# Delta rule: key tiles meet keys and the unit matrix in one product, state products and query products share loads

## The edit

Keys, a copy of the unit matrix (`eye`), the state `S`, queries and values move into one buffer `cS`, and `beside(a, b)` reads two tiles of 128 columns of it as one moving operand of 256. In slot 13 each key tile is loaded once and multiplied with itself and with `eye`: its product and its turn land side by side, and slot 14 has no product any more. In the scan, the second token tile's key is multiplied with `S` and the queries together, and its query with `eye` and `S` together. The first token tile keeps a key-query product and a transpose of its own. Evictions read half banks, ScalarE squares the turned queries in two places, and the sums' load and the decay (`SUMS`, `DECAY`) start two slots and one slot later.

```diff
-DECAY = range(5, 9)
+SUMS, DECAY = 4, range(6, 10)
...
+        def beside(a, b):
+
+            return cS[:, a:a + 2 * (b - a)].rearrange("p (w r) -> p w r", w=2)[:, :, 0:P]
...
+        W4 = [b[:, :].rearrange("p (u w d) -> p u w d", u=2, w=2) for b in B]
...
                     for t in range(TOK):
                         for h in range(HB):
-                            last = nc.tensor.transpose(B4[3 - 2 * t][:, h, :], cT[:, 0, h, t * P:(t + 1) * P], ident)
+                            a = K0 + h * SEQ + t * P
+                            last = mm(W4[2 * t + h // 2][:, h % 2], cS[:, a:a + P], beside(a, I0))
                     last.then_inc(N["pe_ktok"], 1)
-                if s == 14:
-                    pe.wait_ge(N["act_sqk"], 1 + 2 * j + 2)
-                    pe.wait_ge(N["dve_ktail"], 1 + j + 1)
-                    for t in range(TOK):
-                        for h in range(HB):
-                            kc = cT[:, 0, h, t * P:(t + 1) * P]
-                            last = mm(B4[2 + t][:, h, :], kc, kc)
-                    last.then_inc(N["pe_kk"], 1)
...
-                    for t in range(TOK):
-                        for h in range(HB):
-                            last = mm(B4[3 * t][:, h, :], cT[:, 0, h, t * P:(t + 1) * P], cT[:, 2, h, t * P:(t + 1) * P])
-                        last.then_inc(N["pe_kq"], 1)
+                    for h in range(HB):
+                        last = mm(B4[0][:, h, :], cT[0][:, h, 0:P], cT[2][:, h, 0:P])
+                    last.then_inc(N["pe_kq"], 1)
...
                 if s == 2:
                     pe.wait_ge(N["act_s"], 1 + j + 1)
+                    pe.wait_ge(N["act_o0"], 1 + j + 1)
                     for h in range(HB):
-                        mm(B4[1][:, h, :], cT[:, 0, h, P:SEQ], S[:, h, :])
-                        last = mm(B4[0][:, h, :], cT[:, 2, h, P:SEQ], S[:, h, :])
+                        a = S0 + h * P
+                        mm(W4[h // 2][:, h % 2], cT[0][:, h, P:SEQ], beside(a, Q0 + h * SEQ + P))
+                        last = mm(W4[2 + h // 2][:, h % 2], cT[2][:, h, P:SEQ], beside(I0, a))
                     last.then_inc(N["pe_ks"], 1)
                 if s == 3:
                     pe.wait_ge(N["dve_r"], 1 + j + 1)
+                    pe.wait_ge(N["act_sq1"], 1 + j + 1)
...
-                    for t in range(TOK):
-                        for h in range(HB):
-                            last = nc.tensor.transpose(B4[t][:, h, :], cT[:, 2, h, t * P:(t + 1) * P], ident)
+                    for h in range(HB):
+                        last = nc.tensor.transpose(B4[0][:, h, :], cT[2][:, h, 0:P], ident)
                     last.then_inc(N["pe_qtok"], 1)
...
+                if s == 2:
+                    act.wait_ge(N["pe_ks"], 1 + j + 1)
+                    for b in range(2):
+                        last = nc.scalar.activation(AT[:, 4 + 2 * b:6 + 2 * b, :], W4[2 + b][:, :, 0], ACT.Square)
+                    last.then_inc(N["act_sq1"], 1)
...
-                    eg = bc(s_("eg")[:, HB:2 * HB], P)
-                    ch(tt(vn[:, 1], B4[1], eg, ALU.mult))
+                    eg = [bc(s_("eg")[:, HB + 2 * b:HB + 2 * b + 2], P) for b in range(2)]
+                    for b in range(2):
+                        last = tt(vn[:, 1, 2 * b:2 * b + 2], W4[b][:, :, 0], eg[b], ALU.mult)
+                    ch(last)
                     tt(vr[:, 1], vr[:, 1], vn[:, 1], ALU.subtract)
-                    tt(od[:, 1], B4[0], eg, ALU.mult).then_inc(N["dve_r"], 1)
+                    dve.wait_ge(N["act_sq1"], 1 + j + 1)
+                    for b in range(2):
+                        last = tt(od[:, 1, 2 * b:2 * b + 2], W4[2 + b][:, :, 1], eg[b], ALU.mult)
+                    last.then_inc(N["dve_r"], 1)
                     dve.wait_ge(N["dve_r"], 1 + j + 1)
+                    for b in range(2):
+                        i = 4 + 2 * b
+                        last = tt(QKT[:, i:i + 2, :], W4[b][:, :, 1], decm[:, i:i + 2, :], ALU.mult)
+                    last.then_inc(N["dve_qk"], 1)
```

More of the change, by code:

```diff
@@ L122, in tmp @@
             return dn.enter_context(nc.sbuf_tensor(name, shape, F32))
-        cT = tmp("cT", [P, 3, HB, SEQ])
+        K0, I0, S0, Q0, V0 = 0, HB * SEQ, HB * SEQ + P, HB * (SEQ + P) + P, HB * (2 * SEQ + P) + P
+        cS = tmp("cS", [P, V0 + HB * SEQ])
+        cT = [cS[:, a:a + HB * SEQ].rearrange("p (h s) -> p h s", h=HB) for a in (K0, V0, Q0)]
+        eye = cS[:, I0:I0 + P]
+        S = cS[:, S0:S0 + HB * P].rearrange("p (h d) -> p h d", h=HB)
+        def beside(a, b):
+            return cS[:, a:a + 2 * (b - a)].rearrange("p (w r) -> p w r", w=2)[:, :, 0:P]
         decm = tmp("decm", [P, 8, P])
@@ L137, in build @@
         od = tmp("od", [P, 2, HB, P])
-        S = tmp("S", [P, HB, P])
         zs = tmp("zs", [P, 2, NG])
@@ L242, in units @@
             return buf[:, :, :, :].rearrange("p t h d -> p (t h) d")
-        xt4 = [cT[:, 0], cT[:, 1], cT[:, 2], flat(units(vn)).rearrange("p (h s) -> p h s", h=HB)]
+        xt4 = [cT[0], cT[1], cT[2], flat(units(vn)).rearrange("p (h s) -> p h s", h=HB)]
         xres = [b[:, :, :].rearrange("p h s -> p (h s)").rearrange("p (t n) -> p t n", t=TOK) for b in (qT, kT)]
@@ L333, in build @@
         once = """pe_passed pe_ab pe_abT act_ab2 dve_ab2 act_abT dve_two pe_sc0 act_pro dve_pro dve_sc0 act_tot dve_lam act_lam
-            dve_lnT dve_x1 pe_x1T x1f act_x1T dve_x1T pe_y act_beta act_gc pe_gT act_gT act_var dve_var act_root act_sig act_xn pro_chain ln_chain""".split()
+            dve_lnT dve_eye dve_x1 pe_x1T x1f act_x1T dve_x1T pe_y act_beta act_gc pe_gT act_gT act_var dve_var act_root act_sig act_xn pro_chain ln_chain""".split()
         counted = """pe_conv dve_raw dve_conv act_silu dve_cw act_tap
-            dve_g act_past act_decay pe_ktok act_sqk dve_ktail pe_kk dve_at dve_t act_tt dve_a8 pool_t8 dve_x pe_x pe_p dve_p pe_t
+            dve_g act_past act_decay pe_ktok act_sqk dve_ktail dve_at dve_t act_tt dve_a8 pool_t8 dve_x pe_x pe_p dve_p pe_t
             pe_p21 act_p21 pe_x21 act_x21 dve_vS dve_v pe_kq dve_qk
-            pe_z dve_vn pe_so act_s act_o0 pe_ks dve_r pe_o1 dve_o1 pe_qtok act_osq act_sqq
+            pe_z dve_vn pe_so act_s act_o0 pe_ks dve_r pe_o1 dve_o1 act_sq1 pe_qtok act_osq act_sqq
             dve_oh dve_oS pe_oT act_oT dve_oT
@@ L592, in dn_build @@
                     pe.wait_ge(N["act_sqq"], 1 + j)
+                    pe.wait_ge(N["dve_eye"], 1)
                     for t in range(TOK):
                         for h in range(HB):
-                            last = nc.tensor.transpose(B4[3 - 2 * t][:, h, :], cT[:, 0, h, t * P:(t + 1) * P], ident)
+                            a = K0 + h * SEQ + t * P
+                            last = mm(W4[2 * t + h // 2][:, h % 2], cS[:, a:a + P], beside(a, I0))
                     last.then_inc(N["pe_ktok"], 1)
-                if s == 14:
-                    pe.wait_ge(N["act_sqk"], 1 + 2 * j + 2)
-                    pe.wait_ge(N["dve_ktail"], 1 + j + 1)
-                    for t in range(TOK):
-                        for h in range(HB):
-                            kc = cT[:, 0, h, t * P:(t + 1) * P]
-                            last = mm(B4[2 + t][:, h, :], kc, kc)
-                    last.then_inc(N["pe_kk"], 1)
                 if s in GROW:
@@ L662, in dn_scan @@
                     pe.wait_ge(N["dve_vn"], 1 + 2 * j + 1)
-                    pe.wait_ge(N["dve_qk"], 1 + 2 * j + 2)
+                    pe.wait_ge(N["dve_qk"], 1 + 2 * j + 1)
                     for h in range(HB):
@@ L682, in dn_scan @@
                     pe.wait_ge(N["dve_vn"], 1 + 2 * j + 2)
-                    pe.wait_ge(N["act_o0"], 1 + j + 1)
+                    pe.wait_ge(N["dve_qk"], 1 + 2 * j + 2)
                     for h in range(HB):
@@ L983, in dn_conv @@
                             h = 2 * half + i
-                            last = nc.scalar.activation(cT[:, kind, h, :], conv_in(kind, h), ACT.Copy,
+                            last = nc.scalar.activation(cT[kind][:, h, :], conv_in(kind, h), ACT.Copy,
                                                         scale=cw[:, kind, h, CONV - 1:CONV])
@@ L992, in silu @@
                 act.wait_ge(N["dve_conv"], 1 + 6 * j + 2 * kind + 2)
-                nc.scalar.activation(cT[:, kind], cT[:, kind], ACT.Silu).then_inc(N["act_silu"], 1)
+                nc.scalar.activation(cT[kind], cT[kind], ACT.Silu).then_inc(N["act_silu"], 1)
             def past(j, part, parts):
@@ L1010, in dn_build @@
             def dn_build(j, s):
-                if s == 2 and not isinstance(j, int):
+                if s == SUMS and not isinstance(j, int):
                     sums_in(j)
@@ L1024, in dn_build @@
                             i = HB * t + h
-                            last = nc.scalar.activation(QKT[:, i, :], B4[3 - 2 * t][:, h, :], ACT.Square,
+                            last = nc.scalar.activation(QKT[:, i, :], W4[2 * t + h // 2][:, h % 2, 1], ACT.Square,
```

(21 more changed lines are left out.)

## What the kernel has to compute

```python
def chunk_gated_delta_rule(q, k, v, g, beta):     # 16 heads, dk = dv = 128
    ...
    a_mat = jnp.where(strict, jnp.einsum('bhncd,bhnsd->bhncs', k_beta, k) * decay, 0.0)
    ...
    qk = jnp.einsum('bhncd,bhnsd->bhncs', q, k) * decay
    q_dec = q * jnp.exp(g)[..., None]
    k_tail = k * jnp.exp(g[..., -1:] - g)[..., None]
    def step(S, xs):
        v_new = u_c - jnp.einsum('bhcd,bhde->bhce', w_c, S)
        o_c = jnp.einsum('bhcd,bhde->bhce', qd_c, S) + jnp.einsum('bhcs,bhse->bhce', qk_c, v_new)
        S = S * gt_c[..., None, None] + jnp.einsum('bhcd,bhce->bhde', kt_c, v_new)
        return S, o_c
# q and k are l2-normalized over dk, after a causal convolution and silu
```

## The kernel as it stood

| | before |
|---|---|
| time, median of 3 (lowest to highest) | 1903.24 us (1902.1 to 1903.43) |
| the profiled execution's own time, its span | 1903.3 us, 1901.4 us |
| TensorE, granted clock | 0.998 |
| busy: TensorE matmul / weight load | 99% / 82% |
| busy: VectorE / ScalarE / GpSimd | 69% / 48% / 11% |
| HBM read and written | 203 GB/s over the span |
| chain that ended last: TensorE's share | 92% |

### Its profile

The page is one execution under the profiler, slowest core; times in us unless marked ns, Lnnn a source line. Parts: engine busy times, 40 slices in busy tenths (PEclk is TensorE's granted clock), DMA queues, the critical chain, the costliest instruction groups (busy, mean ns, idle before and its releaser), DMA issues.

```text
span 1901.4 us, 30042 instructions
## 1 busy us (share of the span) xinstructions
PE 1885.8 (99%) x9703; PEld 1554.5 (82%) x9703; DVE 1314.3 (69%) x1816; ACT 918.5 (48%) x1270; POOL 216.5 (11%) x480
## 2 busy tenths in 40 slices
PE   9999999999999999999999999999999999999997
PEld 7888888878888888888888887888888888888886
DVE  7878788787766767676577657667775466655656
ACT  5656565554454545456444437444443444443442
POOL 0303031131024232323000000000000000000000
PEclk9999999999999999999999999999999999999999
DMA  7666657574557676766656675555656556655555
GB/s 271 209 193 211 211 190 222 173 241 155 194 190 244 213 248 206 247 211 210 209 189 198 222 248 173 194 193 190 196 192 196 190 191 197 197 191 196 189 190 175
DMA packets 115091, 387.61 MB, mean 204 GB/s; under 512 B 14193, under 2 KB 21169, under 8 KB 114865
## 3 DMA queue, kind: packets, MB, share of 16 engines
q1 hardware_dynamic: 97904, 351.65, 56.5%
q10 hardware_dynamic: 11712, 22.04, 3.6%
q0 software_dynamic: 5376, 12.59, 2.4%
HBM read 367.86 MB, written 18.37 MB: 203 GB/s over the span
## 4 chain that ended last, share of the span: by engine, by line
PE 92%; DVE 3%; issue 1%; POOL 1%; DMA 1%; ACT 1%; SPq 0%; DVEq 0%; ACTq 0%; POOLq 0%
PE pg L476 87%; PE B L476 4%; DVE gates L1451 1%; DVE cT L1451 1%; POOL Tc L1408 1%; DMA qT<-turn_c 1%; ACT whi L854 1%; DVE wlo L1443 0%; DMA raw<-in_weights 0%; POOL Tc L1409 0%; POOL qT L1394 0%; PE B L576 0%; PE B L595 0%; PE B L689 0%; DVE Pm L1443 0%
## 5 line engine op out<-in xcount | busy, mean ns | idle before, releaser
L1443 DVE TENSOR_TENSOR wlo<-raw,whi 128x1024 fp32r<-128x1024 f32 (+1 forms) x640 | 778.9, 1219 | 470.2 <-ACT whi L854 452.8
L854 ACT ACTIVATE whi<-raw 128x1024 fp32r<-128x1024 f32 (+1 forms) x640 | 673.7, 1057 | 731.9 <-PE pg L476 712.5
L476 PE MATMUL pg<-whi,act_x 128*128 128x512 f32 x2960 | 938.6, 393 | 1.7 <-ACT whi L854 1.7
L476 PEld LDWEIGHTS pg<-whi,act_x 128*128 128x128 f32 x2960 | 555.5, 188 | 124.8 <-issue 7.9
L476 PE MATMUL pg<-wlo,act_x 128*128 128x512 f32 x1480 | 574.5, 389 | 0.0
L476 PE MATMUL pg<-whi,act_a 128*128 128x512 f32 x1632 | 504.8, 389 | 0.2 <-DVE act_a L1443 0.2
L476 PEld LDWEIGHTS pg<-whi,act_a 128*128 128x128 f32 x1632 | 306.3, 188 | 64.3 <-DVE act_a L1443 0.8
L476 PEld LDWEIGHTS pg<-wlo,act_x 128*128 128x128 f32 x1480 | 278.1, 188 | 54.6
L476 PE MATMUL pg<-wlo,act_a 128*128 128x512 f32 x816 | 317.4, 389 | 0.0
L476 PEld LDWEIGHTS pg<-wlo,act_a 128*128 128x128 f32 x816 | 153.2, 188 | 31.7
L476 PE MATMUL pg<-whi,act_b 128*128 128x512 f32 x512 | 158.5, 389 | 0.0
(11 more groups left out here) (259 smaller groups left out, 1100.5 us busy)
## 6 DMA issues: line engine op xcount, KB each, us to landing
raw<-in_weights SPq DMA_DIRECT2D x646, 512.0 KB, 4.2
turn_c<-hraw ACTq DMA_DIRECT2D x8, 512.0 KB, 3.9
qT<-turn_c POOLq DMA_DIRECT2D x32, 128.0 KB, 3.2
turn_q<-hraw ACTq DMA_DIRECT2D x6, 512.0 KB, 3.8
gates<-turn_q ACTq DMA_DIRECT2D x24, 128.0 KB, 4.8
turn_p<-gates POOLq DMA_DIRECT2D x12, 192.0 KB, 3.7
gates<-turn_p POOLq DMA_DIRECT2D x48, 48.0 KB, 3.9
decm<-sums_out ACTq DMA_DIRECT2D x4, 512.0 KB, 3.7
```

Of the source, the lines that this page charges most:

```text
L476: return nc.tensor.matmul(o, l, r, start=start, stop=stop)
L854: return nc.scalar.activation(o, i, ACT.Copy, scale=scale)
L1443: return V.tensor_tensor(o, a, b, op)
```

## On the chip

Slower: a run takes 0.63% more time than it did.

| | before | after |
|---|---|---|
| time, median (lowest to highest) | 1903.13 us (1902.1 to 1903.43) | 1915.06 us (1913.85 to 1915.67) |
| ratio to before | | 1.0063, 95% interval 1.0051 to 1.0075 |
| the profiled execution's own time, its span | 1903.3 us, 1901.4 us | 1913.85 us, 1912.0 us |
| TensorE, granted clock | 0.998 | 0.998 |
| TensorE: matmul busy | 1885.8 us | 1890.6 us |

The kernel became slower by 11.9 us, 0.6%. The profiled executions lie 10.6 us apart, and two lines of the table add up to that: 4.8 us more busy time of TensorE and 5.8 us more idle time. The medians lie 1.3 us further apart, as the profiled execution of after is the fastest of its four. Most of that is in the first 50 us, ahead of every changed slot, where TensorE waited 1.7 us for split weights (`whi`) in the profile before and 0.7 us in the one after.

The account below looks back on a forecast made before the run. TensorE was taken to bound the kernel, busy 1885.8 of 1901.4 us, other engines' work hidden. Columns 5.1, less restarts 0.4, plus waits 0.3 gave 5.0 us more: 1908.2 us, range 1905.3 to 1910.8.

Parts of the forecast that it names:

- the term for waits: Longer chain from state products over ScalarE's squares and VectorE's split evictions to the next product: short waits, 0.3 us in all.
- The term for TensorE's own work: Key and query tiles' turns become second halves of products, two records' worth: 48 x 106 ns = 5.1 us more.
- a load saved brings nothing: Merged products on TensorE: a 256-column record takes about two times 106 ns, so sharing a weight load brings nothing back.
- a restart saved: One run of small products per block goes, with the slow matmul restart behind it: some 0.1 us, 0.4 in all.
- the cost of columns: Float32 records on TensorE grow with their columns, read from four 512-column records in 3.8 us; 128 columns take 106 ns.
- The rival by which the kernel would be faster: 106 ns are the load's; 64 to 44 records a block saves 8.5 us, giving 1894.7 us; chance of faster 0.15.

## Looking back

### Why the prediction named the right side and less than half of the loss

The measured loss is 11.9 us (1903.13 to 1915.06 us, ratio 1.0063 with the interval 1.0051 to 1.0075); 5.0 us were predicted, and the time lies above the range, which ended at 1910.8.

**The main cause is a wait that the forecast did not have.** Before, slot 14 held 1.7 us of key products in each block. They stood between the end of the key tiles' turn, from which VectorE, ScalarE and GpSimd prepare the triangular inversion, and slot 21, where TensorE takes up the inversion. TensorE reached slot 21 23.8 us after the turn; in the first block the preparation was ready only 0.22 us earlier, in the other three 1.3 us earlier. The change moves the key products ahead of the chain's start, so TensorE now comes after 22.1 us of its own work and waits: 1.74 us in slot 21 of the first block, 0.63 to 0.98 us in that of the others, and 0.5 to 0.8 us at a time in later slots of the inversion, 8.0 us over the four blocks where it was 1.1. Three runs show it. With product and transpose apart but both in slot 13 the kernel took 1913.47 us with 8.6 us of such waits; with the very same matmuls and the product in slot 14 again it took 1904.56 us with 1.2 us of them. So 8.9 us hang on where the product stands. And the changed kernel with useless products added in slot 18, 6.5 us more busy time, took 1915.08 us, no longer than without them, its waits at 1.5 us.

The same runs part the loss. With only the scan's products merged the kernel is 1.6 us slower than before (1904.56 against 1903.0 us on that chip); moving the key product ahead of the preparation adds 8.9 us; merging it with the turn adds 1.6 us more, which is hardly clear of the spread.

**The step that failed** is the term for waits, set at 0.3 us and looked for in the scan. It was sized by which chains the diff makes longer. The scan's chain did get longer, with squares and split evictions, and the profile shows no wait of TensorE there at all; taking the scan's merged products apart brought 0.8 us, within the spread, and left the inversion's waits at 8.0 us. The chain that hurt grew by only 0.15 to 0.5 us and lost 1.6 us of its cover, that is, of the work that TensorE has to do meanwhile. The forecast took the removed slot-14 run as work to be counted on TensorE alone and did not ask which latency it was hiding; the timeline before showed the margin of 0.22 us. The 1.1 us of waits in the inversion before were no such sign: they belong to a later product of it, and 1.2 us stood there also with the key product back in slot 14.

**The term for TensorE's own work was too large; that it agrees with the busy time is luck.** The forecast said that a float32 product pays for its columns, so that a load saved brings nothing, while a transpose turned into the second half of a product costs twice what it did: 5.1 us, less 0.4 us for a restart saved. TensorE's busy time rose by 4.8 us, close to that. But the runs of small products themselves grew by only 4.0 us, from 6.7 to 7.7 us in each block. Sixteen records of 256 columns took 3.26 us, 204 ns each, where those of 128 columns took 106 ns: not quite double, so that the loads saved give back some 8 ns a record, about 1 us over 128 records (128 x 8 ns), which the forecast put at nothing. The rest of the busy time goes with the waits: with the same 9655 matmuls TensorE was busy for 1888.5 us with the key product in slot 13 and for 1886.8 us with it in slot 14. How a wait becomes busy time is not shown.

The forecast drew the cost of columns from four float32 records of 512 columns, 3.8 us together. They are the first matmuls of the kernel (they start at 1.48 us) and come to 0.95 us each, nine times the 106 ns for four times the columns, at a granted clock of 1.00. So they gave the direction and not the size, and why they are so long stays open; the 204 ns for 256 columns are what settles it.

**The rival by which the kernel would be faster**, that the 106 ns are the load's and a 256-column record costs hardly more, is refuted by the same 204 ns. It was not far-fetched: the Trainium skill, "TensorE: Matmul & The Clock Gate", section "LDWEIGHTS (loading the stationary operand)", gives a load by its columns, and an estimate for 128 columns by it is 107 ns, the same as the spacing of the 128-column records. By that estimate load and columns are about even at 128 columns, and records of that width can't part them; those of 256 columns do, and the columns win.

What stays open: why the later steps of the inversion wait more too (4.0 us in all, 1.1 before). They shrink with the key product in slot 14 and with the useless products in slot 18. In two blocks, with 1.4 us of the waits, VectorE had just waited 0.98 us for a transfer; how that transfer's timing hangs on the change was not tested.

### What to carry to other kernels

Before work is taken out of a queue that is always busy, ask which latency of the other engines it covers, and read how close that chain already is: here the margin was 0.22 us in one block and 1.3 us in the others, and taking 1.7 us of work from each raised the waits from 1.1 to 8.0 us. A removed product saves its time only where the next wait of the engine has room for it; moving the start of the chain or the slot of its consumer along with it is a remedy that was not tried here. And sharing a weight load helps only as far as the load is exposed: for float32 operands of 128 columns it gave back about 8 ns for two records of 106 ns each, while replacing a transpose by a product with the unit matrix doubled its cost.

### What the runs showed of the hardware

A float32 product stands in the trace as two records and a transpose of float32 as one; records of 128 columns start 106 ns apart and those of 256 columns 204 ns apart. A product with the unit matrix, the same turn in effect, therefore costs TensorE about twice the transpose: eight transposes took 0.79 us, and merging them into the products lengthened TensorE's run from 1.70 us for the products alone to 3.26 us.

A matmul that VectorE releases starts some time after VectorE is done: where TensorE stood waiting for the transpose of `Tc`, 0.14 us passed from the end of the transpose to the product.
